# The first half of x, its squares and its root mean square taken in two pieces of 256 tokens

**Profiler page.** The page is one execution under the profiler, slowest core; times in us unless marked ns, Lnnn a source line. Parts: engine busy times, 40 slices in busy tenths (PEclk is TensorE's granted clock), DMA queues, the critical chain, the costliest instruction groups (busy, mean ns, idle before and its releaser), DMA issues.

```text
span 226.2 us, 2751 instructions; the slowest of 8 cores (222.3 to 226.2 us)
## 1 busy us (share of the span) xinstructions
PE 208.3 (92%) x979; PEld 154.9 (68%) x979; DVE 155.1 (69%) x265; ACT 96.3 (43%) x179; POOL 77.7 (34%) x82
## 2 busy tenths in 40 slices
PE   0988859999889999999999999999998999999994
PEld 0948647776675799888888658645676667578763
DVE  2769999999898999996653213306777776568313
ACT  2365245845864553333321211207436536965100
POOL 0000000000000520999659857952208896400000
PEclk9999999999995599999999999999999999999998
DMA  2999999999900003000037319499991328800002
GB/s 56 292 325 334 325 332 340 324 327 306 314 20 0 0 3 93 0 0 3 0 119 254 94 56 272 190 244 293 339 363 57 93 71 189 347 0 0 0 3 93
DMA packets 8511, 36.59 MB, mean 162 GB/s; under 512 B 1201, under 2 KB 1841, under 8 KB 6706
## 3 DMA queue, kind: packets, MB, share of 16 engines
q1 hardware_dynamic: 8498, 36.42, 50.4%
HBM read 35.89 MB, written 0.52 MB: 161 GB/s over the span
## 4 chain that ended last, share of the span: by engine, by line
PE 63%; DVE 19%; ACT 7%; DMA 4%; issue 4%; SPq 1%; DVEq 0%; ACTq 0%
PE ps L414 8%; PE ps L416 8%; PE ps L415 8%; PE ps L586 7%; PE ps L662 6%; DMA xt<-in_x_t 4%; PE ps L495 3%; PE ps L576 3%; PE ps L615 3%; DVE wk L1100 2%; PE ps L520 2%; DVE wv L1100 2%; DVE h_a L1091 2%; PE ps L545 2%; DVE ada_raw L1065 2%
## 5 line engine op out<-in xcount | busy, mean ns | idle before, releaser
L1435 POOL TENSOR_TENSOR rot<-kn,tab_kb 128x256 f32<-128x256 f32 x8 | 7.0, 900 | 77.8 <-DVE kn L1172 77.8
L1450 POOL TENSOR_TENSOR gate_in<-gate_in,small 128x512 f32<-128x512 f32 x16 | 17.1, 1068 | 16.5 <-DMA gate_in<-in_w_gate 16.5
L1453 POOL TENSOR_TENSOR gate_row<-gate_row,gate_in 128x512 f32<-128x512 f32 x16 | 21.3, 1328 | 1.3
L414 PE MATMUL ps<-wk,h_a 128*128 128x512 f32 x32 | 13.3, 417 | 4.8 <-DVE wk L1100 2.9
L1158 DVE TENSOR_REDUCE stat<-sq 128x8 f32<-128x512 f32 (+1 forms) x7 | 4.7, 668 | 16.9 <-ACT sq L824 10.0
L1080 DVE SCALAR_TENSOR_TENSOR xt<-xt,small,r_x 128x512 f32<-128x512 f32 (+1 forms) x17 | 13.7, 813 | 1.6 <-ACT r_x L844 1.5
L414 PE MATMUL ps<-wv,h_a 128*128 128x512 f32 x32 | 14.1, 440 | 0.7 <-ACT r_x L844 0.7
L415 PE MATMUL ps<-wv,h_a 128*128 128x512 f32 x32 | 13.7, 427 | 0.0
L416 PE MATMUL ps<-wv,h_a 128*128 128x512 f32 x32 | 13.6, 426 | 0.0
L414 PE MATMUL ps<-wv,h_b 128*128 128x512 f32 x32 | 13.2, 413 | 0.0
L414 PE MATMUL ps<-wk,h_b 128*128 128x512 f32 x32 | 13.0, 408 | 0.0
(11 more groups left out here) (231 smaller groups left out, 573.6 us busy)
## 6 DMA issues: line engine op xcount, KB each, us to landing
xt<-in_x_t SPq DMA_DIRECT2D x8, 512.0 KB, 8.8
w_slot<-in_w_kv SPq DMA_DIRECT2D x8, 512.0 KB, 10.4
gate_in<-in_w_gate SPq DMA_DIRECT2D x16, 256.0 KB, 3.3
ada_raw<-in_ada SPq DMA_DIRECT2D x3, 1024.0 KB, 14.9
ada_more<-in_ada SPq DMA_DIRECT2D x2, 1024.0 KB, 14.7
ada_third<-in_ada SPq DMA_DIRECT2D x2, 1024.0 KB, 16.6
w_qb<-in_w_own SPq DMA_DIRECT2D x1, 2048.0 KB, 9.7
w_qa<-in_w_own SPq DMA_DIRECT2D x1, 2048.0 KB, 10.1
```

The costliest lines, as they stand in the source:

```text
L414: pe.matmul(o, h_of(slot, 0, k), w[:, k, 0, 0:n], start=(k == 0), stop=False)
L1450: pool.tensor_tensor(gate_in[:, n % 2, :], gate_in[:, n % 2, :], silu_c[:, n // 2:n // 2 + 1].broadcast_to([P, CW]), ALU.mult).then_inc(ga ...
L1453: pool.tensor_tensor(gate_row[:, half], gate_row[:, half], gate_in[:, n % 2, :], ALU.add).then_inc(gate_sum, 1)
```

**Timings so far.**

| | before |
|---|---|
| time, median of 3 runs | 229.46 us (228.15 to 233.22) |
| the profiled execution's own time | 228.12 us |
| its span, slowest core (core 6) | 226.2 us |
| spans of the 8 cores | 222.3 to 226.2 us |
| mean granted TensorE clock, cores 0, 1, 2, 4, 5 / 3, 7 / 6 | 1.000 / 0.985 / 0.975 |
| PE busy | 208.3 us, 92% |
| DVE (VectorE) busy | 155.1 us, 69% |
| ACT (ScalarE) busy | 96.3 us, 43% |
| DMA, mean over the span | 162 GB/s; 292 to 340 GB/s from 5.7 us to 62 us |

**Reference program.**

```python
mod = jax.nn.silu(c) @ w_ada + b_ada
shift, scale, gate = jnp.split(mod, 3, axis=-1)
h = _rmsnorm(x, norm_gain) * (1.0 + scale[:, None, :]) + shift[:, None, :]
proj = h @ w_in
qa, ka, va, ga, qb, kb, vb, gb = jnp.split(proj, IN_SPLITS, axis=-1)
...                       # windowed attention A, differential attention B
y = jnp.concatenate([ya * jax.nn.silu(ga), yb * jax.nn.silu(gb)], axis=-1) @ w_out
return x + gate[:, None, :] * y
```

**Change tried.** The first half of x is loaded as two pieces of 256 tokens, all channels of a token in one piece, each piece in two loads of 512 KB whose rows in SBUF are 1 KB long (before: 4 KB). Piece 0 goes ahead of everything else, as x did; piece 1 goes behind the ada rows and the weights of k = 0. Each piece is squared on ScalarE in two instructions of 128x1024, and summed on TensorE by 16 matmuls whose moving operand is one column of ones and whose stationary operand is a block of squares, which leaves one column of sums (a token per partition). The root and the inverse are then taken on 128x2 values, a diagonal matrix is made on VectorE and a matmul with ones spreads it over the partitions, and ScalarE copies it out. The folding of the squares on VectorE and the reciprocals on 128x256 go. At k = 0 TensorE does six products of piece 0, the 16 sums of piece 1, three products, the spread, three more products, and then the nine products of piece 1. The sums of matmuls that only keep TensorE busy change from 8, 2, 6, 10 to 2, 6, 16.

```diff
-            def x_load(half, q):
-                sp.dma_start(xt[:, half, 2 * q:2 * q + 2, :], x_t[half, q]).then_inc(x_in[4 * half + q], 16)
+            def first_load(piece):
+                for j in range(2):
+                    n = 2 * piece + j
+                    sp.dma_start(xt[:, 0, 4 * j:4 * j + 4, piece_of(piece)[1]],
+                                 x_t[n].rearrange("p (k t) -> p k t", k=4)).then_inc(x_in[n], 16)
+
+            def second_load(q):
+                sp.dma_start(xt[:, 1, 2 * q:2 * q + 2, :],
+                             x_t[4 + q].rearrange("p (k t) -> p k t", k=2)).then_inc(x_in[4 + q], 16)
 
             sp.dma_start(pos_i, positions).then_inc(load, 16)
             params_load(0, load)
             sp.dma_start(const("identity"), consts[:, 0:P]).then_inc(load, 16)
-            for q in range(4):
-                x_load(0, q)
+            first_load(0)
             for k in range(NK):
+                if k == 1:
+                    first_load(1)
                 if k == 3:
                     sp.wait_ge(silu_mm, 1)
                 elif k == 4:
...
-            def add_rows(b, first=False, last=False):
-
-                return pe.matmul(bank[7], ones[:, :], x_sq[:, b, :], start=first, stop=last)
+            def sum_piece(piece):
+
+                for b in (6, 7):
+                    take(b, x_std, piece + 1)
+                for j in range(2):
+                    pe.wait_ge(x_squared, 2 * piece + j + 1)
+                    for t in range(2):
+                        block = slice((2 * piece + t) * P, (2 * piece + t + 1) * P)
+                        for k in range(4 * j, 4 * j + 4):
+                            sums = pe.matmul(bank[6 + t][:, SUM:SUM + 1], x_sq[:, k, block], ones[:, 0:1],
+                                             start=(k == 0), stop=(k == NK - 1))
+                sums.then_inc(x_ssq, 1)
+
+            def spread_piece(piece):
+
+                tokens = piece_of(piece)[1]
+                take(7, x_set, piece + 1)
+                pe.wait_ge(x_diag, piece + 1)
+                pe.matmul(bank[7][:, tokens], ones[:, :], x_sq[:, 2, tokens], start=True, stop=True
+                          ).then_inc(x_spread, 1)
 
 
...
-            keep_busy(8)
-            take(7, x_std, 1)
-            pe.wait_ge(x_summed, 1)
-            add_rows(0, first=True)
             keep_busy(2)
-            pe.wait_ge(x_folded, 3)
-            add_rows(4)
-            pe.wait_ge(x_folded, 4)
-            add_rows(6, last=True).then_inc(x_ssq, 1)
-
+            sum_piece(0)
             keep_busy(6)
             take(6, scale_done, 1)
             pe.wait_ge(setup_act, 1)
...
                 last = pe.matmul(bank[6][:, 0:1], first[:, k, :], silu_c[:, k:k + 1], start=(k == 0), stop=(k == NK - 1))
             last.then_inc(mod_first, 1)
 
-            early = [p for p in PROJ[:N_FIRST] if p[1] < HT // 2]
-            late = [p for p in PROJ[:N_FIRST] if p[1] >= HT // 2]
-            keep_busy(10)
-            for piece, projections in enumerate((early, late)):
+            spread_piece(0)
+            keep_busy(16)
+
+            def first_products(piece, tiles):
+
                 pe.wait_ge(h_lo[0], piece + 1)
-                for kind, s, b in projections:
+                for kind, s, b in tiles:
                     take_for(kind, s, b)
                     pe.wait_ge(w_lo, 1 if kind == "K" else 2)
                     three_products(bank[b], s, wk if kind == "K" else wv, 0)
+
+            first_products(0, PROJ[0:2])
+            sum_piece(1)
+            first_products(0, PROJ[4:5])
+            spread_piece(1)
+            first_products(0, PROJ[5:6])
+            first_products(1, PROJ[2:4])
+            first_products(1, PROJ[6:N_FIRST])
             for k in range(1, NK):
                 pe.wait_ge(h_lo[0], k + 2)
                 for n, (kind, s, b) in enumerate(PROJ[:N_FIRST]):
                     if k == NK - 1 and n == 5:
 
-                        take(7, x_std, 2)
-                        pe.wait_ge(x_summed, 4)
+                        take(7, x_std, 3)
+                        pe.wait_ge(x_summed, 3)
                         for t in range(HT):
                             for block in range(2):
                                 sums = pe.matmul(bank[7][:, t:t + 1], x_sq[:, block, t * P:(t + 1) * P], ones[:, 0:1],
...
-            def squares(half, q):
-
-                act.wait_ge(x_in[4 * half + q], 16)
-                if half:
-                    act.wait_ge(x_ssq, 1)
-                act.activation(x_sq[:, 2 * q:2 * q + 2, :], xt[:, half, 2 * q:2 * q + 2, :], ACT.Square
+            def first_squares(piece):
+
+                tokens = piece_of(piece)[1]
+                for j in range(2):
+                    act.wait_ge(x_in[2 * piece + j], 16)
+                    act.activation(x_sq[:, 4 * j:4 * j + 4, tokens], xt[:, 0, 4 * j:4 * j + 4, tokens], ACT.Square
+                                   ).then_inc(x_squared, 1)
+
+            def second_squares(q):
+
+                act.wait_ge(x_in[4 + q], 16)
+                act.wait_ge(x_spread, 2)
+                act.activation(x_sq[:, 2 * q:2 * q + 2, :], xt[:, 1, 2 * q:2 * q + 2, :], ACT.Square
                                ).then_inc(x_squared, 1)
 
-            def root(half):
-                act.wait_ge(x_ssq, half + 1)
-                act.wait_ge(setup_dve, 1)
-                act.activation(std_c if half else r_x[:, 0, :], bank[7][:, 0:HT] if half else bank[7], ACT.Sqrt,
-                               bias=eps, scale=1.0 / D).then_inc(x_std, 1)
+            def root(n, columns, sums):
+
+                act.wait_ge(x_ssq, n)
+                if n == 1:
+                    act.wait_ge(setup_dve, 1)
+                elif n == 3:
+                    act.wait_ge(x_diag, 2)
+                act.activation(std_c[:, columns], sums, ACT.Sqrt, bias=eps, scale=1.0 / D
+                               ).then_inc(x_std, 1)
+
+            def set_piece(piece):
+
+                tokens = piece_of(piece)[1]
+                act.wait_ge(x_spread, piece + 1)
+                act.activation(r_x[:, 0, tokens], bank[7][:, tokens], ACT.Copy).then_inc(x_set, 1)
 
...
-            for q in range(4):
-                squares(0, q)
-            root(0)
+            first_squares(0)
+            root(1, slice(0, 2), ps[3][:, :, SUM])
             act.wait_ge(silu_mm, 1)
             act.activation(silu_rows[:, :], ps[0][:, :, :].rearrange("p a c -> p (a c)"), ACT.Copy).then_inc(silu_set, 1)
+            set_piece(0)
             split_w(0)
             high_h(0, 0, 0)
-            high_h(0, 0, 1)
+            first_squares(1)
+            root(2, slice(2, 4), ps[3][:, :, SUM])
...
             scale_column(1)
+            set_piece(1)
+            high_h(0, 0, 1)
             for k in range(NK):
                 if k:
                     shift_column(k)
...
-            for n in range(3):
+            for n in range(4):
                 less_turns(n)
-            for q in range(4):
-                if q == 1:
-                    less_turns(3)
-                    link(dve.tensor_scalar(ang_r, ang_r, PI_IN, -PI_IN, ALU.min, ALU.max))
-                elif q == 3:
-                    link(dve.tensor_scalar(ang_c, ang_r, np.pi / 2, None, ALU.add))
-                dve.wait_ge(x_squared, q + 1)
-                dve.tensor_tensor(x_sq[:, 2 * q, :], x_sq[:, 2 * q, :], x_sq[:, 2 * q + 1, :], ALU.add
-                                  ).then_inc(x_folded, 1)
-                if q == 1:
-                    dve.wait_ge(x_folded, 2)
-                    dve.tensor_tensor(x_sq[:, 0, :], x_sq[:, 0, :], x_sq[:, 2, :], ALU.add).then_inc(x_summed, 1)
+            link(dve.tensor_scalar(ang_r, ang_r, PI_IN, -PI_IN, ALU.min, ALU.max))
+            link(dve.tensor_scalar(ang_c, ang_r, np.pi / 2, None, ALU.add))
             link(dve.tensor_scalar(turn_part[:, :], ang_c, PI_IN, -2 * np.pi, ALU.is_gt, ALU.mult))
             link(dve.tensor_tensor(ang_c, ang_c, turn_part[:, :], ALU.add))
             dve.tensor_scalar(ang_c, ang_c, PI_IN, -PI_IN, ALU.min, ALU.max).then_inc(angle_done, 1)
 
-            def inverse_root(half, piece=None):
-                tokens = piece_of(piece)[1]
-                dve.wait_ge(x_std, half + 1)
-                dve.reciprocal(r_x[:, half, tokens], r_x[:, half, tokens]).then_inc(x_rstd, 1)
-
-
+            def inverse_root(n, blocks):
+
+                width = blocks.stop - blocks.start
+                dve.wait_ge(x_std, n)
+                dve.reciprocal(rstd_c[:, blocks], std_c[:, blocks]).then_inc(x_rstd, 1)
+                dve.wait_ge(x_rstd, n)
+                dve.tensor_tensor(root_diag[:, blocks, :], const("identity").unsqueeze(1).broadcast_to([P, width, P]),
+                                  rstd_c[:, blocks].unsqueeze(2).broadcast_to([P, width, P]), ALU.mult
+                                  ).then_inc(x_diag, 1)
 
...
             dve.wait_ge(column_step, 1)
```

(39 more changed lines are left out.)

**Predicted.** The prediction took VectorE to pace the loop from k = 1, so only the loop's start counted: 229.46 + 0.3, less about 0.6 for a median that seemed a bit high, gave 229.1 us, range 226.9 to 231.7.

**After the run.** Slower: a run takes 3.6% more time than it did.

| | before | after |
|---|---|---|
| time, median | 229.01 us (4 runs) | 237.84 us (4 runs) |
| ratio to before | | 1.0358, 95% interval 1.0231 to 1.0485 |
| span of the profiled execution, slowest core | 226.2 us | 235.2 us |
| mean span of the 8 cores | 223.9 us | 232.5 us |
| spans of the 8 cores | 222.3 to 226.2 us | 227.9 to 235.2 us |

The change made the kernel slower, by 3.6%. The last line marks the start of the loop's rhythm, as in the earlier trace rows. It is 7.8 us later in the mean, and the mean span is 8.6 us longer: nearly all of the loss is made before 40 us.

A forecast was written before the change was run, and what follows sets the result against it.

The forecast's parts named there:

- the prices of TensorE's work ahead of the loop: Ahead of the loop: 16 one-column matmuls take 3.7 us; first sums end near 13.7, ada's first column near 16.4 us.
- The lead of the first piece: Ahead of the loop: first low h near 19.7 us instead of 22.5, about 2.9 us sooner.
- The second piece gives the lead back: Piece 1's sums end near 24.8 us, VectorE idles about 4 us; the loop starts 0 to 0.5 us later.
- The steady rhythm and the loads: From k = 1 VectorE's weight split comes every 5.12 us, unchanged; the tail of the loads, saturated to 62 us, stays.
- One to one to the end: The change is worth what it moves the scale sum for k = 2: near 28.4 us, against 28.05.
- The other side: Faster, 227.0 us, if the loop starts 2 us early; slower, 231.5 us, if one-column matmuls lower the slowest core's clock.

**Why the prediction was wrong.**

The forecast was 229.1 us, no change, within 226.9 to 231.7 us; the kernel took 237.84 us in the median of four executions, and 1.036 of before. The main cause is TensorE's clock. The change put 32 matmuls of one column into the path ahead of the loop over k and cut the wide keep-busy matmuls in front of them. TensorE then ran at 1.2 GHz for some 9 us or more ahead of the loop in six of the eight cores (five of them were granted 0.50 to 0.53 from 14.5 to 23 us, the sixth shows it by its durations), and the keep-busy matmuls, ada's first column and the spread behind the sums, in the slowest core the sums too, took up to twice their time. With the same 32 matmuls made 128 columns wide, and nothing else changed, the kernel took 1.007 of before in place of 1.036, and the loop started at 30.4 us instead of 35.7 us (27.9 before). The loop's start is the moment where VectorE begins the scale sum for k = 2, from which its steady rounds run.

- The step that failed: the prices of TensorE's work ahead of the loop. The forecast took eight one-column matmuls at 1.84 us, so 16 at 3.7 us, and put ada's first column, the spread and the first h behind them at the durations of before. The rows were read rightly, but at the high clock, with wide matmuls on both sides, and they were carried over to a place behind only two keep-busy matmuls. In the slowest core the 16 sums took 6.83 us. In the other seven they took 3.7 to 4.5 us, near the forecast, and the work behind them was slow: six keep-busy matmuls 2.8 to 2.9 us in all eight cores (1.50 before), ada's first column 3.41 us in six (1.84 before). In the mean of the cores the first low h ended at 24.2 us against a forecast of 19.7, the second sums were ready at 31.4 against 24.8, and the loop started at 35.7 against 28.4: 4.5 of the 7.3 us were lost by the first low h.
- The keep-busy matmuls. Between the first sums and ada's column the sum left 0.9 us for six of them; they cost 1.5 us at the high clock and 2.9 us as they ran. For the sixteen keep-busy matmuls behind the spread it had no term; they cost 3.7 us at the high clock and up to 6.2 us as they ran, and they stand ahead of the first products and so of the second piece's sums. With the sums wide, eight in place of sixteen brought the loop's start 0.4 us nearer to TensorE's first matmul in the mean of the cores.
- The lead of the first piece. The first low h was to be ready 2.9 us sooner than before. It came later, 26.97 against 22.05 us (starts) in the slowest core and 23.7 against 21.9 in the mean. With the wide sums it started at 20.4 us in the mean, so at full clock 1.5 of the 2.9 us were there: the wide sums ended at 14.6 us in the mean where the forecast had 13.7, and the keep-busy matmuls behind them took 0.6 us more than it had left for them.
- The second piece gives the lead back. The forecast had VectorE idle for about 4 us until the sums of the second piece are done. This step held in kind: before the second inverse it idled 1.2 to 4.6 us over the cores with wide sums and 5.0 to 7.3 us in the kernel as changed. At full clock the second sums were ready at 26.7 us in the mean, 1.9 us after the forecast, and from there to the loop it took 3.7 us, forecast 3.6. So the 2.0 us by which the loop missed its forecast at full clock were lost before the second sums ended. What the change costs at full clock is a loop 2.5 us later and a time 0.7% longer, where the forecast had 0 to 0.5 us; that this is the order of the work is likely, and no run takes it apart further.
- The steady rhythm and the loads. Both were forecast to stay as they were, and both held: VectorE's round for each k took 5.11 us against 5.12, the first piece was squared at 9.50 to 10.56 us against a forecast of 9.8 to 10.9, with rows of 1 KB.
- One to one to the end. The forecast said that the change is worth what it moves the start of the rhythm. Over the profiles, mean start against mean span: 7.8 and 8.6 us later for the change, 9.3 and 9.5 in a second run of it, 2.5 and 2.3 with wide sums. That held in the means, less so in single cores: the slowest one started the loop 11.4 us later and ended 9.0 us later.
- The other side. The forecast named the fall of the clock under one-column matmuls as the way to be slower, but priced it at 231.5 us and gave slower by over 2% a chance of 0.08. The row that it went by is a dip inside the loop, 0.72 for 6 us in one core. The fall came ahead of the loop, where VectorE waited 13.7 us for the two roots in the slowest core, and in six of eight cores. So the mechanism was named, and its place and its size were missed.

The width was tried in the kernel before as well: with its keep-busy matmuls cut from 128 columns to one, same count, the last ten of them (twenty records) took 3.6 to 4.4 us in all eight cores where they had taken 2.48 us, and the loop started 1.9 us later in the mean. In the slowest core TensorE was busy with one-column matmuls for all of the 8 us from 20 to 28 us and was granted 0.50. The time, 1.013 of before with an interval of 0.999 to 1.028, shows no loss for certain. The Trainium skill, "TensorE: Matmul & The Clock Gate", section "Part 1: The HAM clock gate (the "warmup" mystery)", says that "the default state is throttled, and activity releases the throttle". The traces agree with it at the start: the first 16 records of 128 columns take 3.4 to 3.8 us, 0.21 to 0.23 each, and behind wide matmuls a record of 128 columns takes 0.12 us. The busy 8 us of one-column matmuls at 0.50 do not: there TensorE was active without a pause and stayed throttled.

In the first profile of the change all cores also ran the loop at a clock of 0.81 or 0.82 from about 50 to 73 us, 0.26 us a matmul instead of 0.23. In the second it was 0.99 or 1.00 there, and the kernel was as slow, 1.041 of before; so that is not the cause. What brought it on stays open. The same section of the Trainium skill's "TensorE: Matmul & The Clock Gate" tells of such a third level: a peak-current limit that takes a die to 13/16 of the clock once three cores of it run dense matmuls. The trace agrees in level and in load, TensorE busy for 23.00 of 23 us in the slowest core; that the second run of the same kernel, busy for 22.44 of 23 us there, stayed at 1.00 shows that this load didn't bring it on every time.

Not separated is how much of the loss comes from the six keep-busy matmuls that were cut and how much from the width of the sums. With the six put back and the sums narrow, five of the eight cores started the loop by 32.1 us, three at 34.8 to 38.9 us, and single runs took 236.7 to 238.0 us but for one of 261.2 us, no better than the change, since the slowest core sets the time. With wide sums and the six still cut, the work behind the sums ran at the high clock in all eight cores (keep-busy 1.50 us, ada's column 1.84 to 1.85).

**What to carry to other kernels.**

A duration of a small matmul read from a profile is a duration at the clock of its neighbours: before it is multiplied and moved, look at what will stand ahead of it. Where a stretch on the path is made of one-column matmuls, streaming 128 columns cost nothing here (3.72 and 3.74 us for 32 records at the high clock), and the work behind them ran at the high clock. And count whether work kept only to hold the clock, sixteen matmuls or 3.7 us here, stands ahead of something that others wait for; halving them brought 0.4 us here.

**What the runs showed of the hardware.**

- A busy TensorE was granted the low clock. One-column matmuls without a pause, 8.00 us of 8, went with a granted clock of 0.50 in one core of before with narrow keep-busy matmuls. In before itself, where those matmuls are 128 columns wide, the same core was granted 1.00 from 15 to 28 us, busy for 11.27 of the 13.
- At the high clock a record of one column and one of 128 columns take the same time with a new stationary matrix for each: 3.72 us (core 7 of the kernel after) against 3.74 us (wide sums) for 32 records.
- The clock column can miss a low stretch at the start. It shows 1.00 from the first instruction on in every core, although the first 16 records of 128 columns take 3.4 to 3.8 us, 0.21 to 0.23 each, and in one core it showed 1.00 over 10 to 24 us while twelve such records took 2.91 us. Durations of like records are the surer clock.
- Which cores lose the clock changes between runs of one kernel: the loop's start ranged from 32.3 to 39.5 us over the cores in one run, 32.5 to 40.1 us in another, and was not late in the same cores.
